# Odd layer: direct path on TensorE as diagonal blocks, Gelu in the shuffled layout, state inputs two tiles ahead

## What was changed

- The direct path d*u is no longer copied and added: y gets two more matmuls per 128-column block, whose weights are diagonal blocks that hold d as a high and a low bf16 part (`dd`, made once by GpSimd).
- The Gelu is taken straight from PSUM in the shuffled layout, and its bf16 result (`gys`) is what the 16 transfers bring back (`gy`); the wait for `yb`, the addition on VectorE and the fp32 copy are gone.
- The scan is split into three functions (rotate, scans, rotate back); the state inputs and their scan run two tiles ahead of y instead of one, u three tiles ahead, with three buffers for shuffled u and two for the states. The gate has three buffers instead of two.
- The output projection may use all 8 PSUM banks in every tile.
- The first attention scores of C1 are computed in round 6, its first transposes and the second scores before the output projection of the last tile. x gets a fourth buffer, and weight loads of the later passes are reordered.

```diff
+            self.kab = at("kab", [128, 2, 16, 4, 32], BF16, 120)
+            self.dd = at("dd", [128, 2, 16, 128], BF16, 128)
+            self.gys = at("gys", [128, 16, 128], BF16, 140)
+            self.gy = at("gy", [128, 4, T], BF16, 144)
+            self.gate = [self.scr[:, 0, :], self.scr[:, 1, :], at("scr2", [128, T], F32, 152)[:]]
...
     def sync_odd(self, sp):
         P, V, A, G = self.P, self.V, self.A, self.G
-        self.send_u(sp, 1)
-        self.load_x(sp, "L1", 2, ("F0", NT - 1))
-        self.load_x(sp, "L1", 3, ("L1", 0))
+        self.load_x(sp, "L1", 3, ("F0", NT - 1))
+        self.send_u(sp, 2)
         self.load_r(sp, 0)
+        self.load_x(sp, "L1", 4, ("L1", 2))
         for i in range(NT):
             sp.wait_ge(A.s, A["ev", "y", i, 3])
-            self.unshuffle(sp, self.yb, self.yev, self.yb_in, i)
-            if i + 2 < NT:
-                self.send_u(sp, i + 2)
-            if 2 <= i + 2 < NT:
-                nxt = ("L1", i + 4) if i + 4 < NT else ("C1", i + 4 - NT)
-                self.load_x(sp, nxt[0], nxt[1], ("L1", i + 2))
+            if i > 0:
+                sp.wait_ge(P.s, P["gg", i - 1, 7])
+            self.unshuffle(sp, self.gy, self.gys, self.gy_in, i)
+            if 0 < i and i + 3 < NT:
+                self.send_u(sp, i + 3)
+            if i + 3 < NT:
+                nxt = ("L1", i + 5) if i + 5 < NT else ("C1", i + 5 - NT)
+                self.load_x(sp, nxt[0], nxt[1], ("L1", i + 3))
+            if i + 1 == NT:
+
+                self.load_x(sp, "C1", 2, None)
             for c in range(4):
                 sp.wait_ge(G.s, G["x", i, 2 * c + 1])
                 sp.dma_start(out=self.res_d[i][:, 2 * c:2 * c + 2, :], in_=self.xC[:, 2 * c:2 * c + 2, :]).then_inc(self.rst[c].up(("L1", i), 16), 16)
+            if i == 0:
+                self.send_u(sp, 3)
             if i + 1 < NT:
                 self.load_r(sp, i + 1)
-        for c in range(4):
-            sp.wait_ge(self.rst[c].s, self.rst[c]["L1", NT - 1])
-        self.load_x(sp, "C1", 2, None)
 
     def send_u(self, sp, i):
         P, A = self.P, self.A
-        sp.wait_ge(A.s, A["u16", i, 3])
-        if i >= 2:
-            sp.wait_ge(P.s, P["y", i - 2, 3])
-        self.shuffle(sp, self.ush[i % 2], self.u16, self.ush_in[i % 2], i)
+        sp.wait_ge(A.s, A["ev", "u", i, 3])
+        if i >= 3:
+            sp.wait_ge(P.s, P["y", i - 3, 3])
+        self.shuffle(sp, self.ush[i % 3], self.u16, self.ush_in[i % 3], i)
...
+        for k in range(2):
+            g.tensor_tensor(self.dd[:, k], self.ident_bf[:].unsqueeze(1).to_broadcast([128, 16, 128]),
+                            self.dhl[:, k, :].unsqueeze(2).to_broadcast([128, 16, 128]), ALU.mult).then_inc(G.up("dd"))
...
-                g.tensor_tensor(xr, xr, self.scr[:, dc % 2, :], ALU.add).then_inc(G.up(("x", i, dc)))
+                g.tensor_tensor(xr, xr, self.gate[(8 * i + dc) % 3], ALU.add).then_inc(G.up(("x", i, dc)))
...
+    def pe_ahead(self, pe, li, u):
+
         for b in range(4):
             self.pe_turn(pe, li, u, b)
         if u + 1 < NT:
             for b in range(4):
                 self.pe_scores(pe, li, u + 1, b)
-        nxt = self.cross_next(li, u)
+
+    def pe_cross(self, pe, li, u):
+        P, A = self.P, self.A
+        cvw, cpt = self.ca[li][1], self.ca[li][4]
+        if (li, u) != (1, 0):
+            self.pe_ahead(pe, li, u)
...
             if dc == 2:
                 self.pe_sums(pe, ("L1", 1), range(8), LOW)
             if dc == 3:
+                self.pe_u(pe, 1)
+            if dc == 4:
                 self.pe_bu(pe, 0)
-        self.pe_u(pe, 1)
+            if dc == 5:
+                self.pe_sums(pe, ("L1", 2), range(8), LOW)
+        self.pe_u(pe, 2)
+        self.pe_bu(pe, 1)
         for i in range(NT):
             self.pe_y(pe, i)
-            if i + 1 < NT:
-                self.pe_bu(pe, i + 1)
+            if i + 2 < NT:
+                self.pe_bu(pe, i + 2)
             if i == 0:
-                self.pe_sums(pe, ("L1", 2), range(8), LOW)
-            if i + 2 < NT:
-                self.pe_u(pe, i + 2)
-            if i == NT - 1:
+                self.pe_sums(pe, ("L1", 3), range(8), LOW)
+            elif i + 3 < NT:
+                self.pe_u(pe, i + 3)
+            if i == NT - 2:
                 for b in range(4):
                     self.pe_scores(pe, 1, 0, b)
+            if i == NT - 1:
+                self.pe_ahead(pe, 1, 0)
             self.pe_odd_out(pe, i)
+            if i == 0:
+                self.pe_u(pe, 3)
+            nxt = self.odd_next(i)
+            if nxt is not None:
+                self.pe_sums(pe, nxt, range(8), LOW)
+
+    def odd_next(self, i):
+
+        if i + 4 < NT:
+            return ("L1", i + 4)
+        return ("C1", (0, 1, None, 2)[i + 4 - NT]) if i != NT - 2 else None
...
                 pe.matmul(o, m(self.kab[:, 0, q]), us[:, q, :], start=True, stop=False)
+                for k2 in range(2):
+                    pe.matmul(o, self.dd[:, k2, q, :], us[:, q, :], start=False, stop=False)
                 pe.matmul(self.chunks(o, 1), m(self.kab[:, 1, q]), self.chunks(us[:, q, :], 0), start=False, stop=False)
...
-        nxt = ("L1", i + 3) if i + 3 < NT else (("C1", i + 3 - NT) if i < NT - 1 else None)
+        pe.wait_ge(self.gy_in.s, self.gy_in[i])
         for dc in range(8):
             for nm, o, rd in (("oa", 0, "v"), ("gg", 1024, "a")):
-                first = (lambda kc: pe.wait_ge(A.s, A["gy", i, kc])) if (dc, o) == (0, 0) else None
-                self.group(pe, (nm, i, dc), rd, lambda kc: self.l1_wo[:, kc, o + dc * 128:o + (dc + 1) * 128], lambda kc: self.gy[:, kc, :], 4,
-                           LOW if i + 1 < NT else ALL, first=first)
-        if nxt is not None:
-            self.pe_sums(pe, nxt, range(8), LOW)
+                self.group(pe, (nm, i, dc), rd, lambda kc: self.l1_wo[:, kc, o + dc * 128:o + (dc + 1) * 128], lambda kc: self.gy[:, kc, :], 4)
...
     def act_odd(self, a):
         P, V, A, G = self.P, self.V, self.A, self.G
         self.act_u(a, 0)
-        self.act_squares(a, ("L1", 1), range(8))
-        self.act_rstd(a, ("L1", 1))
-        self.act_u(a, 1)
+        for i in (1, 2):
+            self.act_squares(a, ("L1", i), range(8))
+            self.act_rstd(a, ("L1", i))
+            self.act_u(a, i)
         for i in range(NT):
+            if i > 0:
+                a.wait_ge(self.gy_in.s, self.gy_in[i - 1])
             for k in range(4):
                 a.wait_ge(P.s, P["y", i, k])
-                a.activation(self.yev[:, 4 * k:4 * k + 4, :], self.bank_of(("y", i, k)).rearrange("p (j n) -> p j n", j=4), AF.Copy).then_inc(A.up(("ev", "y", i, k)))
+                a.activation(self.gys[:, 4 * k:4 * k + 4, :], self.bank_of(("y", i, k)).rearrange("p (j n) -> p j n", j=4), AF.Gelu).then_inc(A.up(("ev", "y", i, k)))
             if i == 0:
-                self.act_squares(a, ("L1", 2), range(8))
-                self.act_rstd(a, ("L1", 2))
+                self.act_squares(a, ("L1", 3), range(8))
+                self.act_rstd(a, ("L1", 3))
+            elif i + 3 < NT:
+                self.act_u(a, i + 3)
+            if i == NT - 2:
+                for b in range(4):
+                    self.act_exp(a, 1, 0, b)
             if i == NT - 1:
-                self.act_exp(a, 1, 0, 0)
-            for cc in range(4):
-                a.wait_ge(V.s, V["yd", i, cc])
-                a.activation(self.gy[:, cc, :], self.yb[:, cc, :], AF.Gelu).then_inc(A.up(("gy", i, cc)))
-            if i + 2 < NT:
-                self.act_u(a, i + 2)
-            if i == NT - 1:
-                for b in range(1, 4):
-                    self.act_exp(a, 1, 0, b)
-            nxt = ("L1", i + 3) if i + 3 < NT else (("C1", i + 3 - NT) if i < NT - 1 else None)
-            if nxt is not None:
+                for b in range(4):
+                    self.act_turn(a, 1, 0, b)
+                for b in range(4):
+                    self.act_exp(a, 1, 1, b)
+            nxt = self.odd_next(i)
+            if nxt is not None and i > 0:
                 self.act_squares(a, nxt, range(4))
             for dc in range(8):
+                n = 8 * i + dc
                 a.wait_ge(P.s, P["gg", i, dc])
-                if dc >= 2:
-                    a.wait_ge(G.s, G["x", i, dc - 2])
-                elif i > 0:
-                    a.wait_ge(G.s, G["x", i - 1, dc + 6])
-                a.activation(self.scr[:, dc % 2, :], self.bank_of(("gg", i, dc)), AF.Sigmoid).then_inc(A.up(("ev", "gg", i, dc)))
+                if n >= 3:
+                    a.wait_ge(G.s, G["x", (n - 3) // 8, (n - 3) % 8])
+                a.activation(self.gate[n % 3], self.bank_of(("gg", i, dc)), AF.Sigmoid).then_inc(A.up(("ev", "gg", i, dc)))
+            if i == 0:
+                self.act_u(a, 3)
+                self.act_squares(a, nxt, range(4))
...
+        self.dve_rotate(v, 0)
+        resid(5)
+        self.dve_norm(v, ("L1", 2), ("u", 1, 3))
```

(157 more changed lines are left out.)

89 lines of the change are left out of this document (38 added, 51 removed).

## The program it belongs to

```python
def s5_layer(u, lam_re, lam_im, log_dt, b_re, b_im, c_re, c_im, d_skip):
    ...
    ug = uf.reshape(bn, s, C_GROUPS, C_GROUP_CH).transpose(1, 0, 2, 3)
    bu_r = jnp.einsum('sbgc,gpc->sbgp', ug, bbr)
    bu_i = jnp.einsum('sbgc,gpc->sbgp', ug, bbi)
    _, _, xr, xi = lax.associative_scan(_complex_affine_combine, (a_r, a_i, bu_r, bu_i), axis=0)
    y = (jnp.einsum('sbgp,gcp->sbgc', xr, c_re.astype(f32))
         - jnp.einsum('sbgp,gcp->sbgc', xi, c_im.astype(f32)))
    y = y.transpose(1, 0, 2, 3).reshape(bn, s, C_WIDTH) + d_skip.astype(f32) * uf
    return y.astype(u.dtype)
...
    for i in range(DEPTH):
        j = i // 2
        if i % 2 == 0:
            ...
        else:
            hn = rmsnorm(x, o_norm[j])
            u = hn @ o_w_in[j]
            y = s5_layer(u, o_lam_re[j], o_lam_im[j], o_log_dt[j], o_b_re[j], o_b_im[j],
                         o_c_re[j], o_c_im[j], o_d[j])
            o = jax.nn.gelu(y) @ o_w_out[j]
            mix = o[..., :D_MODEL] * jax.nn.sigmoid(o[..., D_MODEL:])
        x = x + mix
        x = x + cross_attention(rmsnorm(x, ca_norm[i]), rmsnorm(mem, ca_mem_norm[i]),
                                ca_wq[i], ca_wk[i], ca_wv[i], ca_wo[i])
        x = x + swiglu(rmsnorm(x, ffn_norm[i]), ffn_w_gate[i], ffn_w_up[i], ffn_w_down[i])
    return rmsnorm(x, final_norm)
```

## The kernel as it stood

| what | value |
| --- | --- |
| time, median of 3 runs | 3756.33 us (3741.8 to 4272.49) |
| profiled execution, its own time | 3767.2 us |
| its span on the slowest core (core 2) | 3765.7 us |
| spans of the 8 cores | 3715.0 to 3765.7 us |
| mean granted TensorE clock, by core | 0.937 to 0.944 |
| busy share: TensorE, VectorE, ScalarE, GpSimd | 88%, 38%, 32%, 6% |

### Its profile

One profiled execution on the slowest core, in us unless ns is written; L12 is line 12 of the kernel. 1 busy time (PEld: TensorE's weight loads), 2 busy tenths in 40 slices (PEclk: granted clock), 3 DMA queues, 4 the chain that ended last, 5 costly groups with the idle time before them and its releaser, 6 DMA issues.

```text
span 3765.7 us, 49200 instructions; the slowest of 8 cores (3715.0 to 3765.7 us)
## 1 busy us (share of the span) xinstructions
PE 3295.8 (88%) x17160; PEld 1598.4 (42%) x17160; DVE 1423.5 (38%) x2390; ACT 1198.0 (32%) x2346; POOL 239.3 (6%) x190
## 2 busy tenths in 40 slices
PE   2428989978999999999998678758999999999998
PEld 1204544534444444444444344424444444444443
DVE  3604444545642212222214466745652222222222
ACT  1234554544531221112211334434532322223221
POOL 2030000000000000000000122311000000000000
PEclk9668999989999999999998788879999999999999
DMA  7770424247753111110113645546662110111101
GB/s 142 150 211 18 101 63 106 59 116 168 190 143 74 31 40 45 45 40 17 34 45 110 183 133 152 149 120 162 177 171 56 45 45 1 45 45 45 45 1 45
DMA packets 149133, 336.11 MB, mean 89 GB/s; under 512 B 66208, under 2 KB 82720, under 8 KB 141600
## 3 DMA queue, kind: packets, MB, share of 16 engines
q1 hardware_dynamic: 141120, 256.90, 22.7%
q0 software_dynamic: 7776, 76.06, 10.9%
HBM read 256.91 MB, written 115.87 MB: 99 GB/s over the span
## 4 chain that ended last, share of the span: by engine, by line
PE 70%; DVE 8%; DMA 8%; SPq 6%; ACT 4%; issue 3%; DVEq 0%; ACTq 0%; POOL 0%; POOLq 0%
PE ps L543 64%; SPq L272 4%; PE ps L535 2%; DMA scr_m<-stg 2%; PE ps L684 2%; DMA mask<-c_mask 1%; ACT sq L898 1%; ACT bsh L1032 1%; DVE scr L1561 1%; DMA yb<-yev 1%; DMA scr_vw<-stg 1%; PE ps L866 1%; PE ps L738 1%; DMA xB<-scr_res 1%; DMA scr_w<-w1r 1%
## 5 line engine op out<-in xcount | busy, mean ns | idle before, releaser
L543 PE MATMUL ps<-xn,wgu 128*128 128x512 bf16 x5632 | 1228.7, 379 | 3.2 <-DVE xn L1201 2.6
L543 PEld LDWEIGHTS ps<-xn,wgu 128*128 128x128 bf16 x5632 | 551.2, 98 | 670.8 <-issue 7.8
L1118 ACT ACTIVATE scr<-ps 128x512 f32<-128x512 f32 x352 | 210.0, 597 | 1311.0 <-PE ps L543 1310.3
L543 PE MATMUL ps<-hid,wdn 128*128 128x512 bf16 x2816 | 612.0, 379 | 0.0
L1506 DVE TENSOR_TENSOR hid<-scr,ps 128x512 bf16<-128x512 f32 x352 | 242.1, 688 | 975.3 <-PE ps L543 768.1
L543 PEld LDWEIGHTS ps<-hid,wdn 128*128 128x128 bf16 x2816 | 275.8, 98 | 332.6 <-issue 1.4
L543 PE MATMUL ps<-xn,l_wi 128*128 128x512 bf16 x1024 | 249.8, 403 | 23.1 <-DVE xn L1201 11.3
L543 PE MATMUL ps<-gy,l_wo 128*128 128x512 bf16 x512 | 150.6, 451 | 111.8 <-DVE scr L1561 66.5
L543 PE MATMUL ps<-cpt,cvw 128*128 128x512 bf16 x1024 | 233.5, 388 | 5.7 <-ACT cpt L1094 5.7
L543 PE MATMUL ps<-cm,xn 128*128 128x512 bf16 x1024 | 223.9, 379 | 0.0
L535 PE MATMUL ps<-sq,ones_bf 128*128 128x512 bf16 x448 | 134.9, 392 | 91.7 <-ACT sq L898 78.5
(11 more groups left out here) (259 smaller groups left out, 2792.0 us busy)
## 6 DMA issues: line engine op xcount, KB each, us to landing
xA<-scr_res SPq DMA_DIRECT2D x68, 512.0 KB, 6.9
xB<-scr_res SPq DMA_DIRECT2D x68, 512.0 KB, 7.7
scr_res<-xC SPq DMA_DIRECT2D x60, 512.0 KB, 4.1
xC<-scr_res SPq DMA_DIRECT2D x56, 512.0 KB, 8.6
scr_res<-xA SPq DMA_DIRECT2D x52, 512.0 KB, 4.3
scr_res<-xB SPq DMA_DIRECT2D x48, 512.0 KB, 4.0
wgu<-ffn_gu POOLq DMA_DIRECT2D x22, 1024.0 KB, 14.6
wdn<-ffn_dn POOLq DMA_DIRECT2D x8, 1408.0 KB, 30.6
```

The lines of the kernel that those rows point to most:

```text
L543: i = pe.matmul(pb, lhs(k), rhs(k), start=k == 0, stop=k == n - 1)
L1118: a.activation(self.scr[:, hc % 2, :], self.bank_of(("ga", li, u, hc)), AF.Silu).then_inc(A.up(("ev", "ga", li, u, hc)))
```

## Timing with the edit

Run time went down by 2.9%.

The changed kernel took 0.9714 of the time before, with a 95% interval of 0.9628 to 0.9799: it is faster. The profiled execution took 3644.2 us, with a span of 3642.7 us on the slowest core, against 3767.2 us before. The medians over all executions, 3735.81 us changed, which lies above the predicted range, and 3869.84 us before (four each), contain executions in which a die was held at a lower clock, a state for which the prediction had no term; the ratio leaves them out, and the changed kernel's two others took 3639.27 and 3644.21 us.

What follows compares the result with a forecast made beforehand. The prediction took TensorE as the new bound at 46 us a tile. Savings of 60, 29, 12 and 10 us made 111 us of 3756, giving 3645 us, between 3595 and 3705 us.

Steps and rivals of the forecast that it cites:

- The ring: Odd pass: y's return through 16 transfers, VectorE's addition, the next tile's scan and its y set the 55.5 us tile.
- VectorE's wait for y's way back: Odd pass before the change: VectorE waits 99.5 us in 8 tiles for yb, 12.4 us each.
- its addition: VectorE's adding of the direct path in the odd pass, 2.5 us a tile, which the change removes.
- TensorE as the new bound: Odd pass: with the scan two tiles ahead, TensorE limits each tile, taken as 46 us.
- The term for them: 32 added short matmuls a tile on TensorE, priced at 0.12 us each like state-input matmuls: 3.8 us a tile.
- The sum: Savings forecast over middle rounds, two longer rounds, the pass's end and its start: 111 us of 3756 us.
- The start: Beginning of the odd pass: 10 us allowed as saved, called a guess.
- The middle rounds: Six rounds of the odd pass, each saving about 10 us, 60 us in all.
- The two long rounds: Odd-pass rounds of 64 and 61 us, forecast to come to about 48 us, 29 us saved.
- The end: Last 73 us, 57 us of it busy, filled by first scores and transposes: 12 us saved.
- The way to the other side: SyncE's queue delays y's return behind residual store and reload; tiles stay at 56 us plus 3.8 us TensorE work: 3787 us.

## Review

### Why the prediction held in its mechanism, and where its sizes failed

**The main cause.** The gain comes from the scan running two tiles ahead of y. With that undone, the direct path staying on TensorE, the kernel took 0.9937 of the time before instead of 0.9714, a round took 53.8 us instead of 44.7 us, and 85 of the 118 us saved in the odd and cross-attention passes were gone (10 us of the 85 are a wait for weights of cross-attention, whose load comes a round later with the shorter lead). Before the change, a round of 56.0 us ran in a ring: y out of PSUM, its way back, VectorE's addition, the scan of the next tile, y of the next tile.

**The ring was named rightly, but two links have very unlike weights.** The prediction had VectorE's wait for y's way back (12.4 us a tile) and its addition as what the change takes out of the ring. The runs put the weights so, in us per round:

| | scan one tile ahead | scan two tiles ahead |
| --- | --- | --- |
| addition and Gelu behind the way back | 56.0 (the kernel before) | 46.6 |
| direct path and Gelu ahead of the way back | 53.8 | 44.7 |

The lead takes 9.1 to 9.4 us off a round, the new direct path 1.9 to 2.2 us. The cells are not quite of one kind: the kernel before also has four PSUM banks and two gate buffers, which with the long lead cost 1.0 us a round, and the upper right kernel, which put an addition back behind the way back, added y to itself in bf16, which is somewhat lighter than the old addition. Dropping the wait alone helps little: with a lead of one tile the scan's steps are still threaded between the gate products of the same round, and y then waits for the scan, 45.1 us in 8 tiles.

**TensorE as the new bound, 46 us a round: right.** The round is 44.7 us, with TensorE busy 41.7 us of 44.5 us in one of them. Leaving out the diagonal matmuls took 2.4 us off the round, so the round follows TensorE's work. The term for them, 3.8 us a tile at 0.12 us each, was too high by about 1.4 us: it priced them like the state-input matmuls.

**The step that failed: the sizes in the sum.** The sum gave 111 us: six middle rounds at 10 us, 29 us for the two long rounds, 12 us for the end, 10 us for the start. Measured by stretches of the profiled executions, 118 us were saved. That the two are so close is luck, since every term missed, by 14 to 25 us, two too high and two too low.

- The start was guessed at 10 us. Up to the first output projection 3.1 us were saved, and the first round became 8.7 us longer (55.7 to 64.5 us): a second projection of u falls into it, and TensorE is busy 55.6 us there instead of 43.9 us. A deeper lead has to be filled first.
- The middle rounds were put at six times 10 us. There are five ahead of the two long ones; the first of them is the one that became longer, and the other four save 11 us each, 44 us.
- The two long rounds, of tiles 5 and 6, were to come to 48 us each, 29 us saved. They came to 42.5 and 37.5 us, 42.6 us saved, although some 15.7 us of work came to them from the end: TensorE's idle time in them, 26.6 and 18.7 us, went down to 2.6 and 0.0 us.
- The end, put at 12 us, saved 37.2 us. This term was mis-sized most. It counted TensorE's idle time, 73 less 57 us, and filled part of it. The idle time did fall by 12.7 us, from 17.4 to 4.7 us; some 15.7 us more are the first transposes and second scores, which moved ahead into the round of tile 6; the other 9 us are what is left, and fit the same work at a higher granted clock (0.99 instead of 0.95), which the term left out.

Taken together, from the output projection of tile 5 on, 41 us were forecast and 79.8 us saved. TensorE's idle time there fell from 62.7 to 7.3 us, so 55 us of the 80 us are idle time that vanished; the prediction had filled only a part of it.

**The clock returned a part of the end.** In the last rounds before the change TensorE waited up to 17 us at a time, and behind such waits it was granted half its clock. Two stretches of the round of tile 6 before the change, just behind waits of 17.0 and 7.1 us:

```profile
2468.10:2472.50 4.40, 4.40 (x10) 1.36 (x11) 4.02 (x4) 3.91 (x8) 0.00 (x0) 0.50 0.00 0
2481.40:2486.00 4.60, 4.60 (x12) 1.49 (x12) 4.15 (x5) 0.60 (x1) 4.29 (x2) 0.50 0.00 2
```

At full clock these 9.0 us of work would take half, so some 4.5 us of that round are the clock's, an estimate. (The 0.83 of the whole round can't be used for this: it is a mean over the waits too.) In the changed kernel the stretch from the output projection of tile 6 to 50 us behind that of tile 7 has hardly a wait, and the granted clock is 1.00. The Trainium skill, page "TensorE: Matmul & The Clock Gate", section "Part 1: The HAM clock gate", says that the default state is throttled and that activity releases the throttle; the granted clock of 1.00 in the stretch without waits, against 0.50 behind the two waits, agrees. The middle rounds of the changed kernel do not fit it so simply: there 0.50 was granted for 6 us in which TensorE was busy without a gap, and the measurement decides.

**The other parts have a share.** With the first attention scores and transposes put back to their old places, 18.9 us returned at the end: a wait of 14.5 us for y's way back opened in the round of tile 6, which the scores had covered. With four PSUM banks and two gate buffers for the output projection, the two passes took 18.5 us more, and a round 45.7 us. Both kernels remain faster than before (0.9795 and 0.9788, intervals up to 0.984 and 0.9859). The effects of the parts overlap: the lead, the place of the direct path, the early scores, and the banks and buffers, undone one by one, give back 85, 34, 20 and 19 us, which is more than the 118 us together.

**The way to the other side did not come.** SyncE's queue, with the way back of y behind the store and reload of the residual, was to hold the round at 56 us. In the trace TensorE waits for y's way back 15.5 us in the whole pass, before the projections of tiles 0 and 5; in the rounds between, the state inputs and the projection of u cover it.

### What to carry to other kernels

When several engines share a loop and none is full, draw the ring of waits and ask which link can be taken a tile ahead: here one more tile of lead for the scan was worth 9 us of a 56 us round, and removing an addition and a wait from the same ring without it only 2 us. Work moved ahead has to be paid for once in the first round, and it runs out in the last ones, where a next stage's independent work must cover the same waits. A wait on TensorE costs more than its length where the matmuls behind it are granted a lower clock, as the 4.4 us at 0.50 behind the wait of 17 us here, so read the clock of the busy stretch behind a wait, and not the mean over both.

### What the runs showed of the hardware

TensorE's clock falls twice within a middle round, though the engine is busy in 41.7 of 44.5 us. The first fall has no wait ahead of it. Stretches of the changed kernel (columns as above):

```profile
2201.70:2215.00 13.30, 13.30 (x175) 13.30 (x174) 12.75 (x17) 6.16 (x8) 0.15 (x1) 0.98 0.94 358
2215.00:2221.00 6.00, 6.00 (x31) 3.53 (x29) 3.59 (x5) 0.17 (x1) 0.00 (x0) 0.50 0.22 44
2222.00:2240.00 18.00, 18.00 (x84) 8.03 (x82) 12.55 (x17) 8.62 (x14) 8.09 (x4) 1.00 0.21 46
2246.00:2248.00 2.00, 2.00 (x22) 2.00 (x20) 2.00 (x2) 1.90 (x3) 0.00 (x0) 0.50 1.03 418
2250.00:2255.00 5.00, 5.00 (x80) 5.00 (x79) 5.00 (x9) 1.98 (x5) 0.00 (x0) 1.00 1.02 392
```

TensorE is busy all the time from 2201.70 to 2240 us. In the first 13.3 us it does the 128- and 64-column matmuls of y and most of the state inputs; the level is at 0.50 in the last state inputs and the first part of the projection of u (512 columns), and at 1.00 in the rest of it and in the output projection.

The second fall comes behind two short waits for the sums of squares (line 551). The timeline shows them, then the first matmul of some blocks of y (line 900), start, length and idle before:

```profile
2240.96 1.02 PE L551 MATMUL ps<-sq,ones_bf 128*128 128x512 bf16 x4 [0.84 <-DVE scr L1612]
...
2243.47 1.93 PE L551 MATMUL ps<-sq,ones_bf 128*128 128x512 bf16 x4 [1.49 <-ACT sq L935]
...
2246.87 0.35 PE L900 MATMUL ps<-ush,kab 128*128 128x128 bf16 x1
...
2247.72 0.35 PE L900 MATMUL ps<-ush,kab 128*128 128x128 bf16 x1
...
2249.64 0.25 PE L900 MATMUL ps<-ush,kab 128*128 128x128 bf16 x1
...
2250.14 0.25 PE L900 MATMUL ps<-ush,kab 128*128 128x128 bf16 x1
```

A block takes 0.85 us behind the two waits of 0.84 and 1.49 us, where the granted clock is 0.50 (2246 to 2248 us), and 0.50 us a little later, where it is 1.00 (2250 to 2255 us). These are the two clock levels, 1.2 and 2.4 GHz, and the mean of 0.88 over the round is a mix of both. Why the level fell at these two places was not tested.

The level does not cost every matmul the same. The 64 state-input matmuls of a tile took 7.58 us where the mean granted clock was 0.54, and 7.59 us where it was 0.83:

```profile
2166.22:2173.62 7.40, 7.40 (x64) 7.40 (x65) 1.92 (x3) 0.00 (x0) 0.00 (x0) 0.54 0.99 302
2209.73:2217.14 7.41, 7.41 (x68) 7.41 (x66) 5.18 (x8) 0.60 (x1) 0.00 (x0) 0.83 0.62 212
```
